# The second layer's two normalisation transitions in two halves of 256 tokens

## The diff under test

The code that laid out layer 0's transitions now lays out both layers'. In layer 1 the 512 tokens are two parts, 0 to 256 and 256 to 512. The last matmuls ahead of each transition (8 chunks of `w_out`, and the 8 chunks of the last block of `w_ffn_out`) are done over the first 256 tokens, then, with the same chunks loaded, rounded and subtracted a second time, over the last 256. The first part's residual, squares and normalisation are laid between those late chunks; the second part's come behind them. The output is sent in two parts too.

```diff
-        piece = lambda *ks: modk(1, w, ks)
+        piece = lambda *ks: modk(1, w, ks) if L == 0 else None
...
+        late(0)
+        order.append(("mean", L, w, 0))
+        late(1)
+        ahead(0)
+        take(0)
+        steps("res", 0, (0, 1))
+        take(1)
+        piece(0)
+        for i in range(4):
+            late(2 + i)
+            ahead(1 + i)
+            steps("sq", 0, ((0,), (1, 2), (3, 4), (5, 6, 7))[i])
+            piece(1 + i)
+            if i < 3:
+                steps("res", 0, (2 * i + 2, 2 * i + 3))
+            take(2 + i)
+        if more:
+            order.append(("rstd",) + nxt + (0,))
...
+        late(6)
+        ahead(5)
+        steps("nrm", 0, range(3))
+        late(7)
+        ahead(6)
+        take(6)
+        piece(5, 6)
+        steps("nrm", 0, range(3, KT))
+        ahead(7)
+        take(7)
+        if not more:
+            order.append(("send", 0))
+            order.append(("mean", L, w, 1))
+            steps("res", 1, range(KT))
+            order.append(("send", 1))
+            return
+        order.append(("head", L, w, 0, 0))
+        order.append(("mean", L, w, 1))
+        piece(7)
+        steps("res", 1, range(KT))
+        order.append(("head", L, w, 1, 0))
+        steps("sq", 1, range(KT))
...
+        order.append(("rstd",) + nxt + (1,))
+        steps("nrm", 1, range(KT))
+        order.append(("head", L, w, 0, 1))
...
+        order.append(("head", L, w, 1, 1))
-        if L == 0:
...
-        else:
-            order.append(("mean", L, w, 0))
-            steps("res", 0, range(KT))
-            if more:
-                steps("sq", 0, range(KT))
-                order.append(("rstd",) + nxt + (0,))
-                steps("nrm", 0, range(KT))
-                order.extend((("head", L, w, 0, 0), ("head", L, w, 1, 0)))
-            else:
-                order.append(("send", 0))
...
-    return [(0, SEQ, 0), (SEQ, TOK, 1)] if both else [(0, SEQ, 0)]
+    return [(0, SEQ, 0), (SEQ, TOK, 1)] if both else [(0, SEQ // 2, 0), (SEQ // 2, SEQ, 0)]
...
-    return KT * (2 * w if L == 0 else 4 + w)
+    return KT * 2 * (2 * L + w)
...
                 elif kind == "send":
+                    t0, t1, _ = parts(("res", 1))[e[1]]
                     for k in range(0, KT, 2):
-                        act.wait_ge(xnew_ready, KT + RES[("res", 1, 1, 0, k + 1)])
-                        act.dma_start(out[:, k:k + 2, :], x[:, k:k + 2, 0:SEQ]).then_inc(out_sent, 16)
-                    act.wait_ge(out_sent, 16 * (KT // 2))
+                        act.wait_ge(xnew_ready, KT + RES[("res", 1, 1, e[1], k + 1)])
+                        act.dma_start(out[:, k:k + 2, t0:t1], x[:, k:k + 2, t0:t1]).then_inc(out_sent, 16)
+                    if e[1]:
+                        act.wait_ge(out_sent, 16 * KT)
```

More of the change, by code:

```diff
@@ L109, in ahead @@
             order.append(("ahead", L, w, m))
-        if L == 0:
-            late(0)
-            order.append(("mean", L, w, 0))
[L114 to L127, removed]
-            order.append(("rstd",) + nxt + (0,))
[L129 to L151, removed]
-        else:
-            order.append(("mean", L, w, 0))
-            steps("res", 0, range(KT))
-            if more:
-                steps("sq", 0, range(KT))
-                order.append(("rstd",) + nxt + (0,))
-                steps("nrm", 0, range(KT))
-                order.extend((("head", L, w, 0, 0), ("head", L, w, 1, 0)))
-            else:
-                order.append(("send", 0))
@@ new lines, in tail @@
+        if L == 0 and w:
+            order.append(("keep", 1, 0))
+        late(6)
[15 more added lines that the diff above has]
+        order.append(("head", L, w, 0, 0))
@@ L163, in build_order @@
+        order.append(("mean", L, w, 1))
[3 more added lines that the diff above has]
+        steps("sq", 1, range(KT))
+        if L == 0 and w:
+            order.append(("keep", 1, 1))
+        order.append(("rstd",) + nxt + (1,))
+        steps("nrm", 1, range(KT))
+        order.append(("head", L, w, 0, 1))
+        if L == 0:
+            order.append(("mturn", 1, w))
+        order.append(("head", L, w, 1, 1))
     for L in range(DEPTH):
```

## The program it belongs to

```python
for i in range(DEPTH):                       # DEPTH = 2
    ...
    h_lat = modulate(rmsnorm(x, g_mix_pre[i]), mod_lat[0], mod_lat[1])
    y_lat, _, _ = token_mixer(h_lat, *mix_w, s_f, s_b)      # ends with  y = (...) @ w_out[i]
    x = x + mod_lat[2] * rmsnorm(y_lat, g_mix_post[i])      # transition 0 of the layer
    h = modulate(rmsnorm(x, g_ffn_pre[i]), shift, scale)
    a, u = jnp.split(h @ w_ffn_in[i], 2, axis=-1)
    y = (silu(a) * u) @ w_ffn_out[i]
    x = x + gate * rmsnorm(y, g_ffn_post[i])                # transition 1 of the layer
```

## The kernel as it stood

| what | before |
|---|---|
| time, median of 3 (lowest, highest) | 1793.74 us (1792.3, 1801.79) |
| the profiled execution's own time | 1791.2 us |
| its span | 1789.4 us |
| TensorE matmul busy | 1684.3 us, 94% |
| VectorE, ScalarE, GpSimd busy | 37%, 29%, 32% |
| w_lo of a chunk on GpSimd (L572), mean of 219 | 2398 ns |
| w_hi of a chunk on ScalarE (L873), mean of 219 | 1042 ns |
| chain of waits: TensorE, VectorE | 72%, 9% |
| stream chunks loaded | 219 x 512 KB |
| HBM traffic over the span | 103 GB/s |

### Its profile

One profiled execution on the slowest core, in us unless ns is written; L12 is line 12 of the kernel. 1 busy time (PEld: TensorE's weight loads), 2 busy tenths in 40 slices (PEclk: granted clock), 3 DMA queues, 4 the chain that ended last, 5 costly groups with the idle time before them and its releaser, 6 DMA issues.

```text
span 1789.4 us, 22456 instructions
## 1 busy us (share of the span) xinstructions
PE 1684.3 (94%) x9084; PEld 1353.3 (76%) x9084; DVE 665.7 (37%) x847; ACT 516.7 (29%) x752; POOL 572.5 (32%) x259
## 2 busy tenths in 40 slices
PE   5799999999899999999999988999998899999995
PEld 1577877877578888888888856778786588888884
DVE  1510236558832111111112696115647521122136
ACT  3533213422432211221122245242322422222220
POOL 0522222115332222232232443233304444444433
PEclk9899999999999999999999999999989999999998
DMA  8434342124521122122112374342213133333221
GB/s 329 167 117 143 118 142 96 46 94 153 188 67 63 59 62 69 59 59 71 59 59 70 94 259 143 118 141 72 82 49 105 47 97 96 100 95 94 94 97 67
DMA packets 47867, 185.18 MB, mean 103 GB/s; under 512 B 4854, under 2 KB 8822, under 8 KB 41144
## 3 DMA queue, kind: packets, MB, share of 16 engines
q1 hardware_dynamic: 40816, 168.48, 28.2%
q10 hardware_dynamic: 6984, 15.75, 2.4%
HBM read 175.83 MB, written 8.39 MB: 103 GB/s over the span
## 4 chain that ended last, share of the span: by engine, by line
PE 72%; issue 12%; DVE 9%; POOL 3%; ACT 3%; DMA 1%; ACTq 0%; DVEq 0%; POOLq 0%
PE A L617 61%; POOL w_lo L572 2%; PE A L785 2%; DVE x L1309 2%; DVE y L1316 2%; PE A L781 1%; DVE y L1308 1%; PE N L849 1%; DVE h_lo L1321 1%; DMA posc<-pos_col 1%; PE G L756 1%; DVE sqb L1283 1%; PE N L769 1%; PE A L792 1%; PE A L749 1%
## 5 line engine op out<-in xcount | busy, mean ns | idle before, releaser
L572 POOL TENSOR_TENSOR w_lo<-raw,w_hi 128x1024 fp32r<-128x1024 f32 (+1 forms) x219 | 525.0, 2398 | 1111.6 <-ACT w_hi L873 1111.6
L617 PE MATMUL A<-h_hi,w_hi 128*128 128x512 f32 (+1 forms) x1808 | 570.2, 363 | 33.7 <-DVE h_lo L1321 22.5
L617 PE MATMUL A<-h_lo,w_hi 128*128 128x512 f32 (+1 forms) x1808 | 558.6, 356 | 0.0
L617 PE MATMUL A<-h_hi,w_lo 128*128 128x512 f32 (+1 forms) x1808 | 557.6, 356 | 0.0
L873 ACT ACTIVATE w_hi<-raw 128x1024 fp32r<-128x1024 f32 (+1 forms) x219 | 228.1, 1042 | 811.8 <-PE A L617 773.4
L617 PEld LDWEIGHTS A<-h_hi,w_hi 128*128 128x128 f32 x1808 | 306.2, 190 | 111.5 <-issue 19.8
L617 PEld LDWEIGHTS A<-h_lo,w_hi 128*128 128x128 f32 x1808 | 307.9, 191 | 49.4 <-issue 0.2
L617 PEld LDWEIGHTS A<-h_hi,w_lo 128*128 128x128 f32 x1808 | 306.4, 190 | 51.3
L1293 DVE TENSOR_TENSOR sqb<-sqb,A 128x768 f32<-128x768 f32 (+1 forms) x44 | 36.1, 821 | 427.0 <-PE A L617 426.7
L617 PE MATMUL A<-g_hi,w_hi 128*128 128x512 f32 (+1 forms) x528 | 169.5, 360 | 0.5 <-DVE g_lo L1296 0.4
L617 PE MATMUL A<-g_lo,w_hi 128*128 128x512 f32 (+1 forms) x528 | 168.0, 357 | 0.0
(11 more groups left out here) (131 smaller groups left out, 1219.9 us busy)
## 6 DMA issues: line engine op xcount, KB each, us to landing
raw<-stream SPq DMA_DIRECT2D x219, 512.0 KB, 3.5
mraw<-modw SPq DMA_DIRECT2D x42, 1024.0 KB, 4.9
raw<-modw SPq DMA_DIRECT2D x6, 1024.0 KB, 15.0
x<-x_keep ACTq DMA_DIRECT2D x4, 1536.0 KB, 8.0
x_keep<-x ACTq DMA_DIRECT2D x4, 1024.0 KB, 7.2
x<-xT SPq DMA_DIRECT2D x1, 2048.0 KB, 9.5
x_keep<-x ACTq DMA_DIRECT2D x4, 512.0 KB, 6.2
out_dram<-x ACTq DMA_DIRECT2D x4, 512.0 KB, 2.8
```

What stands on the lines that cost most here:

```text
L572: pool.tensor_tensor(w_lo[:, n % RING, 0:WIDTH[n]], raw[:, n % RAW, 0:WIDTH[n]], w_hi[:, n % RING, 0:WIDTH[n]].bitcast(F32), ALU.subtract) ...
L617: m = pe.matmul(dst[:, t0:t1], a, b[:, k, t0:t1], start=(first and p == 0), stop=(last and p == 2))
```

## Timing with the edit

Change in run time: +1.5%.

| | before | after |
|---|---|---|
| time, median | 1797.76 us (4 runs) | 1822.03 us (4 runs) |
| ratio to before | 1 | 1.0147, 95% interval 1.011 to 1.0183 |
| the profiled execution's own time, its span | 1791.2, 1789.4 us | 1817.03, 1815.2 us |
| stream chunks loaded | 219 | 235 |
| TensorE busy, share | 1684.3 us, 94% | 1700.1 us, 94% |

The change made the kernel 1.5% slower: some 26 us by the ratio, 24.3 us between the medians, 25.8 us between the spans of the two traces. The runs of either kernel fall in two groups some 9 us apart (before 1792.3, 1793.74 and 1801.79, 1802.07 us; after 1817.03, 1818.12 and 1825.93, 1826.47 us), and both traces are of the quicker group. Lines of the page after: its span, the chain by engine, and the transfers of weight chunks.

What follows compares the result with a forecast made beforehand. TensorE was taken to bound layer 1 except in the two transitions, where chunk supply would set the pace. First transition no gain within 5 us, the end 6 to 8 us lost: in sum +6 us, 1800 us, range 1786 to 1811.

Steps and rivals of the forecast that it cites:

- Which limit would act: Layer 1's two transitions: two raw buffers supply a chunk per 3.6 us, slower than TensorE's 2.9 us, so supply sets the pace.
- The step that failed: First transition: last late chunk multiplied about 1391 us, first half normalised and last sum taken about 1396 us.
- The size of the first transition: First transition: heads done about 1416 us, against 1416 before; no gain, within 5 us.
- the second half's chain behind it: First transition, after the last sum: the second half's chain takes some 17 us.
- The size of the second transition: Kernel's end: last take at 1785 us, residual ends near 1792 instead of 1785.5; 6 to 8 us lost.
- The 15 and 7 us that the change could win at best: First half's chains under late matmuls: at best some 15 us off the first transition, 7 off the second.
- The rival named: Both transitions: first half's chain really hidden, 12 us off the first, nothing lost in the second, 1781 us; faster, chance 0.13.

## Review

### Why the prediction was wrong

The prediction was 1800 us, +6 us, with a range to 1811 and 0.45 on no difference over 0.5%; measured was 1822 us, by the ratio +26. Two stretches of the traces hold layer 1's two transitions: from the start of `w_out` to the start of `w_ffn_out`'s last block, which grew by 14.1 us, and from there to the end of the residual, which grew by 11.8. The cause of the outcome is the second stream: streaming sixteen instead of eight chunks in each transition, each for half the matmul time. Over the two stretches it cost 27.5 us alone, with both transitions otherwise as before; with the first half's steps laid between the chunks, as in the change, 26.0; and the same with half as much to load, round and subtract for each chunk, all matmuls done, 7.0. The chunks loaded a second time are the late chunks, counted from 0.

- **Which limit would act.** It was said that chunks and not TensorE would set the pace, because a raw buffer's round of 7.2 us gives 3.6 us a chunk and TensorE needs 2.9. The round was right, 7.2 us in the trace after. The late chunk on which GpSimd's first residual multiply waits was ready 29.4 us after the start of the last transition, as forecast, but at 1374.3 us in the first one, where 1371 was forecast. Most of these 3 us are a term that the sum put at nothing: two transfers that bring `x` back, issued at 1335.7 us, run beside the first weight transfers there. One weight transfer, issued at 1342.4 us, kept ScalarE waiting until 1348.7, some 6.3 us instead of 3.6. Transfers of the change from 1335 to 1350 us, with their median time to landing:

```profile
x<-x_keep ACTq DMA_DIRECT2D x2, 1536.0 KB, 8.9
raw<-stream SPq DMA_DIRECT2D x2, 512.0 KB, 5.1
```

- **The step that failed: "the last late chunk is multiplied about 1391 us, the first half is normalised and the last sum taken about 1396 us".** The last late chunk was multiplied at 1399.1 us, 8 us later, and the last sum ended at 1408.3, 12 us later. I let VectorE's instructions between the takes (a take brings a finished tile out of TensorE's accumulator and frees it) cost their undisturbed 0.42 to 0.5 us. Beside GpSimd's 2.4 us subtractions one of them took up to 2.6 us. VectorE waited for nothing from 1374.98 to 1395.4 us, and takes 1, 2, 3 and 4 (the first is take 0) came at 1377.5, 1382.6, 1387.2 and 1392.0 us, 4.8 us apart, though a chunk could come every 3.6. From VectorE's timeline, the takes (COPY) and what stood between them:

```profile
1377.45 0.41 DVE L1281 COPY y<-A 128x256 f32<-128x256 f32 x1
...
1379.22 3.40 DVE L1310 SCALAR_TENSOR_TENSOR x<-y,coef,x 128x256 f32<-128x256 f32 x2
1382.55 0.41 DVE L1281 COPY y<-A 128x256 f32<-128x256 f32 x1
...
1384.25 3.03 DVE L1310 SCALAR_TENSOR_TENSOR x<-y,coef,x 128x256 f32<-128x256 f32 x2
...
1388.53 2.62 DVE L1309 TENSOR_TENSOR y<-y,rstd 128x256 f32<-128x256 f32 x1
```

  With the 2.54 us residual step at 1374.98, these six instructions took 8.9 us more than alone. With half-width chunks, beside subtractions of 1.3 to 1.5 us, the last sum came 61.9 us after the start of the stretch, near the 60.7 forecast, against 72.6 in the change; with transfers of 1.9 us and full subtractions it came 71.4 us after.
- **The size of the first transition.** Forecast no loss within 5 us, measured +14.1 us. Of this 12 us are the late last sum; the second half's chain behind it (1408.3 us to the last low part of the normalised tokens, about 1427.5) took 19 us where 17 were forecast.
- **The size of the second transition.** Forecast 6 to 8 us lost, measured 11.8. The last take came 49.5 us after the start of the stretch, forecast 46.4: slow steps on VectorE again, and at the end 1.5 us of a slower TensorE clock (below). From the last take to the end of the residual 7 us were forecast and 9.9 measured. The residual itself took 6.8 of them (1805.8 to 1812.6); the other 3.1 are the last square, the mean and its root ahead of it, for which the forecast left no room.
- **The 15 and 7 us that the change could win at best.** They were named and then written off against the cost of loading the chunks twice, which was right as to the sign. The runs add why so little is hidden: half the tokens have not half the chain. From the last sum to the end of the computing the last transition took 14.8 us with 512 tokens (1771.4 to 1786.2) and 8.6 with 256; from the last sum to the last normalised tile the first one took 31 us and 19. And the half that was laid under the matmuls held the takes up by nearly as much as it took out of the chain. Against the kernel with the second stream and each transition in one block, the last sum came 15.4 and 7.3 us later in the two transitions, for 18.1 and 6.2 us less behind it; net, interleaving is worth 1.5 us with full chunks and 2 with half-width ones.
- **The rival named, that transfers land sooner and takes don't queue behind GpSimd.** Tried on its two parts: with transfers of 1.9 instead of 3.6 us the two transitions together got 2 us shorter, and with the first half's residual multiply taken off GpSimd 2 us too. Neither was the price.

What the supply costs is not one limit but two that lie close together. With the transfers alone made short, VectorE, slowed by GpSimd, kept the pace: +23.8 us over the two stretches. With the subtraction made light and the round kept long, ScalarE's and GpSimd's wait for the chunks kept it: +35.3 us at 4.1 us a chunk, by my estimate +21 at the change's own pace. With both made lighter the kernel got down to +7.0 us. How the 26 us would split between the two is therefore not a question with an answer here. Whether a third raw buffer would help was not tried.

TensorE's clock is a rival that the prediction did not name. Its granted clock was 0.50 (1.2 GHz) at the start of the first stretch, where it had been idle for 2.17 us, and the first 28 matmuls took 6.1 us instead of 3.4; before the change it was 1.00 (2.4 GHz) at that place. In the last transition it stood idle for 1.43 and 2.24 us, and then 16 matmuls took 3.4 us instead of 1.9. That is 2.7 and 1.5 us of TensorE's time, by my estimate the most that the slower clock can have added at these two places. It isn't the main cause: over the two stretches TensorE was busy 419.6 us before, 436.5 in the change and 431.0 with half-width chunks, so at most 5.5 of the 19 us between the last two can be its own.

### What to carry to other kernels

Splitting a pass over weights by tokens doubles the number of weight chunks and halves the matmul time of each; before laying anything between the two passes, price the passes alone: time to load, round and split a chunk, by the number of buffers, against the halved matmul time. Then price the engines that the interleaved steps run on at the rate they have beside the busier neighbour, not at their rate alone, since a take that comes late holds TensorE as surely as a missing chunk. And if one limit is lifted and little moves, look for a second one at nearly the same height before giving the theory up.

### What was unexpected of the hardware

VectorE's square or add over 128 x 256 elements, with both inputs in SBUF, took 0.42 us alone and up to 2.65 us when it met a subtraction of GpSimd, so that it ended 0.3 us behind the end of GpSimd's instruction and did not take twice its own time; its copies from the accumulators stayed at 0.42 us throughout. The halved token count therefore saved next to nothing on such an instruction: an add of 128 x 512 had taken 0.69 us alone, and in the kernel before 2.77 us, the mean of seven beside GpSimd's subtractions in layer 1's `w_out`.

The landing time of a weight transfer fell much less than its size: 3.6 us for 512 KB, 2.6 for 256 KB, 1.9 for 64 KB. The Trainium skill, "DMA: Bandwidth & Descriptors", section "Anatomy of one DMA — SWDGE (gpsimd) path", puts a nearly constant 2.0 us, with the time for the bytes on top, on a transfer from GpSimd's queue. No run here has one: these were issued by SyncE, and the 64 KB at 1.9 us lie near that.

The same instructions ahead of the change did not always take the same time: `w_out` of layer 1 began at 1334.6 to 1335.7 us in six of the traces, but at 1339.1 and 1344.7 in the kernels with the multiply on VectorE and with the stream alone. The windows of the latter's trace show a lower granted clock of TensorE from 300 to 600 us, a mean of 0.94 of the full 2.4 GHz (columns: window, its length, busy us and count of PE, PEld, DVE, ACT, POOL, then PEclk, DMA share, GB/s), where the kernel before had 0.98:

```profile
300.00:600.00 300.00, 285.94 (x1594) 233.65 (x1595) 158.56 (x225) 97.91 (x159) 90.36 (x40) 0.94 0.28 95
```

These up to 9 us ahead of the change have nothing to do with it, which is why stretches between two equal instructions were compared here.
